# VectorE's preparation of a scan placed operation by operation, tiles normed in later rounds, one job place with its own banks

## What was changed

VectorE's preparation of a tile stood in blocks after `take_t` of some levels: both scans of a piece together, all of the centring of a piece together, both products of a key together. It is split into single operations, and two tables (one for tile 1, one for tiles 2 and 3) give each its place, after `take_x` ("x1" to "x5") or after `take_t` ("t1" to "t5") of a level. The reciprocals of the norm, three in a row before, are placed one by one in the same way, and the product that weighs `nb` leaves the job's spot. Tile 0 is normed from round 10 on (before: 6), tile 1 from round 12 on (before: 10). The job at spot 3 writes banks G[2:4] in place of G[0:2], and waits for the masking of the next cell instead of for the eviction of spot 2; the job at spot 4 writes G[0] or G[1] and waits for the eviction of spot 3. ScalarE's exponentials of the centres come two places later, and one of its deviations three levels later.

```diff
@@ -740,7 +740,7 @@
         return [(i, u) for i in range(2) for pair in zip(zero, one) for u in pair]
     SLOTS_JOB = 5
     PREP = {1: 0, 2: 4, 3: 8}
-    NORM = {0: 6, 1: 10, 2: 14}
+    NORM = {0: 10, 1: 12, 2: 14}
 
     def bufs(t):
         s = keep["wide"] if t % 2 == 0 else set1
@@ -870,8 +870,9 @@
         if p == TAIL:
             return [G[k % 4]]
         if k == 4:
-            return [G[2 + jobs(p, k).index(job)]]
-        return [G[1]] if job[0] in ("bonus", "gate") else G[0:2]
+            return [G[jobs(p, k).index(job)]]
+        two = G[2:4] if k == 3 else G[0:2]
+        return two[1:2] if job[0] in ("bonus", "gate") else two
 
     spot_of = {job: (p, k) for p in range(-1, TAIL + 1) for k in range(spots_of(p)) for job in jobs(p, k)}
 
@@ -971,7 +972,7 @@
 
         def normed(t, c):
             y = z[:, T_K + t, piece(c)]
-            eng.wait_ge(spread_v, 3 * t + c + 1)
+            eng.wait_ge(spread_v, 9 * t + 3 * c + 3)
             eng.tensor_tensor(y, y, gt[:, (3 * t + c) % 2], ALU.mult).then_inc(yn_p, 1)
             eng.wait_ge(yn_p, 9 * t + 3 * c + 1)
             eng.tensor_scalar(y, y, head(t, "ln_w"), head(t, "ln_b"), ALU.mult, ALU.add).then_inc(yn_p, 1)
@@ -990,7 +991,7 @@
                     bonus(t, ((3, 2), (3, 4), (3, 5)).index((r, q)))
             for t, base in NORM.items():
                 r = p - base
-                spots = ((2, 1), (2, 3), (3, 2))
+                spots = ((2, 2), (2, 4), (3, 3))
                 if (r, q) in spots:
                     normed(t, spots.index((r, q)))
 
@@ -1155,12 +1156,12 @@
                 spots = ((2, 2), (2, 3), (2, 4), (2, 5), (3, 1), (3, 2))
                 if (r, q) in spots:
                     j = spots.index((r, q))
-                    if j == 0:
+                    if j == 4:
                         centres(t)
                     exps(t, j // 2, j % 2)
             for t, base in NORM.items():
                 r = p - base
-                spots = ((0, 5), (1, 1), (2, 3))
+                spots = ((0, 5), (1, 4), (2, 3))
                 if (r, q) in spots:
                     deviation(t, spots.index((r, q)))
 
@@ -1228,35 +1229,42 @@
         k_a = par[:, PCOLS["head"][0] + HP["k_a"]:PCOLS["head"][1]:10]
         eng.tensor_scalar(ka1[:], k_a, -1.0, 1.0, ALU.mult, ALU.add).then_inc(par_v, 1)
 
-        def scans(t, c):
+        def scan(t, c, d):
             kr, kh, _ = bufs(t)
             eng.wait_ge(job_s, taken[("w", t, c)])
-            eng.tensor_tensor_scan(kh[:, 0, piece(c)], reset[:], kr[:, 0, 0, piece(c)], 0.0, ALU.mult, ALU.add).then_inc(span_v, 1)
-            eng.tensor_tensor_scan(kr[:, 1, 0, piece(c)], reset[:], kh[:, 1, piece(c)], 0.0, ALU.mult, ALU.add).then_inc(span_v, 1)
-
-        def centre(t, c):
+            src, dst = ((kr[:, 0, 0], kh[:, 0]), (kh[:, 1], kr[:, 1, 0]))[d]
+            eng.tensor_tensor_scan(dst[:, piece(c)], reset[:], src[:, piece(c)], 0.0, ALU.mult, ALU.add).then_inc(span_v, 1)
+
+        def sums_of(t, c):
             kr, kh, _ = bufs(t)
+            return kh[:, 0, piece(c)], kr[:, 1, 0, piece(c)]
+
+        def parts_of(c):
             NC = PIECE // CH
-            parts = ((0, 2, 1), (2, NC, 2)) if c == 0 else ((0, NC, c * NC + 2),)
+            return ((0, 2, 1), (2, NC, 2)) if c == 0 else ((0, NC, c * NC + 2),)
+
+        def halves(t, c):
             eng.wait_ge(span_v, 21 * t + 7 * c + 2)
             if t > 0:
                 eng.wait_ge(ec_s, t)
-            sums = (kh[:, 0, piece(c)], kr[:, 1, 0, piece(c)])
             for d in range(2):
-                for lo, hi, at in parts:
-                    ins = eng.tensor_scalar(ht[:, d, at + lo:at + hi], sums[d].rearrange("p (n c) -> p n c", c=CH)[:, lo:hi, CH - 1],
+                for lo, hi, at in parts_of(c):
+                    ins = eng.tensor_scalar(ht[:, d, at + lo:at + hi], sums_of(t, c)[d].rearrange("p (n c) -> p n c", c=CH)[:, lo:hi, CH - 1],
                                             0.5, None, ALU.mult)
             ins.then_inc(span_v, 1)
+
+        def centre(t, c, d):
             eng.wait_ge(span_v, 21 * t + 7 * c + 3)
-            for d in range(2):
-                for lo, hi, at in parts:
-                    s3 = sums[d].rearrange("p (n c) -> p n c", c=CH)[:, lo:hi]
-                    ins = eng.tensor_tensor(s3, s3, ht[:, d, at + lo:at + hi].unsqueeze(2).to_broadcast([P, hi - lo, CH]), ALU.subtract)
-                ins.then_inc(span_v, 1)
-            own = (kr[:, 0, 0, piece(c)], kh[:, 1, piece(c)])
-            for d in range(2):
-                eng.wait_ge(span_v, 21 * t + 7 * c + 4 + d)
-                eng.tensor_tensor(own[d], sums[d], own[d], ALU.subtract).then_inc(span_v, 1)
+            for lo, hi, at in parts_of(c):
+                s3 = sums_of(t, c)[d].rearrange("p (n c) -> p n c", c=CH)[:, lo:hi]
+                ins = eng.tensor_tensor(s3, s3, ht[:, d, at + lo:at + hi].unsqueeze(2).to_broadcast([P, hi - lo, CH]), ALU.subtract)
+            ins.then_inc(span_v, 1)
+
+        def own(t, c, d):
+            kr, kh, _ = bufs(t)
+            x = (kr[:, 0, 0, piece(c)], kh[:, 1, piece(c)])[d]
+            eng.wait_ge(span_v, 21 * t + 7 * c + 4 + d)
+            eng.tensor_tensor(x, sums_of(t, c)[d], x, ALU.subtract).then_inc(span_v, 1)
 
         def invert(t):
             eng.wait_ge(job_s, taken[("ks", t, 0)])
@@ -1265,7 +1273,6 @@
             eng.reciprocal(rt[:], rt[:]).then_inc(par_v, 1)
 
         def unit(t, c):
-            nb = bufs(t)[2]
             kx = z[:, T_K + t, piece(c)]
             eng.wait_ge(kd_p, 3 * t + c + 1)
             eng.wait_ge(job_p, order_pe[("kb", t, c)])
@@ -1273,24 +1280,29 @@
             for m, b in enumerate(bank_of("kb", t, c)):
                 eng.scalar_tensor_tensor(k3[:, :, m], k3[:, :, m], head(t, "k_k"), b[:, 0:PIECE // 2].rearrange("p (b x) -> p b x", x=CH),
                                          ALU.mult, ALU.mult).then_inc(job_v, 1)
+
+        def weigh(t, c):
+            nb = bufs(t)[2]
+            kx = z[:, T_K + t, piece(c)]
             eng.wait_ge(job_v, taken[("kb", t, c)])
             eng.wait_ge(rate_s, 3 * t + c + 1)
             eng.scalar_tensor_tensor(nb[:, :, piece(c)], nb[:, :, piece(c)], -1.0, kx.unsqueeze(1).to_broadcast([P, 2, PIECE]),
                                      ALU.mult, ALU.mult).then_inc(unit_v, 1)
 
-        def spread(t, c):
-
-            x = gt[:, (3 * t + c) % 2]
+        def spread(t, c, j):
+
+            x = gt[:, (3 * t + c) % 2, j * P:(j + 1) * P]
             eng.wait_ge(job_s, taken[("var", t, c)])
-            for j in range(3):
-                ins = eng.reciprocal(x[:, j * P:(j + 1) * P], x[:, j * P:(j + 1) * P])
-            ins.then_inc(spread_v, 1)
-
-        def keys(t, c):
+            eng.reciprocal(x, x).then_inc(spread_v, 1)
+
+        def key_nb(t, c):
             _, kh, nb = bufs(t)
             eng.wait_ge(exp_s, 3 * t + c + 1)
             eng.wait_ge(unit_v, 3 * t + c + 1)
             eng.tensor_tensor(nb[:, :, piece(c)], nb[:, :, piece(c)], kh[:, :, piece(c)], ALU.mult)
+
+        def key_kh(t, c):
+            _, kh, _ = bufs(t)
             eng.tensor_tensor(kh[:, :, piece(c)], kh[:, :, piece(c)], kdt[:, :, piece(c)], ALU.mult).then_inc(khnb_v, 1)
 
         def factors(t):
@@ -1399,24 +1411,35 @@
             for name, t, c in jobs(p, k):
                 take_job(name, t, c)
 
-        def between(p, q):
+
+        FIRST = {(0, "t1"): ("s00",), (0, "t2"): ("s01",), (0, "x3"): ("h0", "c00"), (0, "x4"): ("c01", "o00", "o01"),
+                 (0, "x5"): ("s10",), (0, "t5"): ("inv", "s11"), (1, "t1"): ("h1", "c10", "c11"), (1, "t2"): ("o10",), (1, "x3"): ("o11", "s20"),
+                 (1, "x4"): ("s21",), (1, "x5"): ("h2", "c20"), (2, "t1"): ("c21", "o20"), (2, "t2"): ("o21",), (2, "x3"): ("u0",),
+                 (2, "x4"): ("n0",), (2, "x5"): ("u1",), (2, "t5"): ("u2",), (3, "t1"): ("k0",), (3, "t2"): ("n1",), (3, "x3"): ("k1",),
+                 (3, "t3"): ("f", "n2"), (3, "x4"): ("k2",)}
+        LATER = {(0, "t5"): ("inv", "s00"), (1, "t1"): ("s01",), (1, "t2"): ("h0", "c00"), (1, "x3"): ("c01", "o00"), (1, "x4"): ("o01", "s10"),
+                 (1, "x5"): ("s11",), (1, "t5"): ("h1", "c10"), (2, "t1"): ("c11", "o10"), (2, "t2"): ("o11",), (2, "x3"): ("s20",),
+                 (2, "x4"): ("s21", "u0"), (2, "x5"): ("h2", "c20", "c21"), (2, "t5"): ("o20", "o21"), (3, "x1"): ("u1",), (3, "t1"): ("n0", "k0"),
+                 (3, "t2"): ("n1",), (3, "x3"): ("k1",), (3, "t3"): ("f", "u2"), (3, "x4"): ("n2", "k2")}
+        SPREAD = {(1, "x5"): (0, 0), (1, "t5"): (0, 1), (2, "x1"): (0, 2), (2, "t1"): (1, 0), (2, "t2"): (1, 1), (2, "x3"): (1, 2),
+                  (3, "x1"): (2, 0), (3, "t1"): (2, 1), (3, "t2"): (2, 2)}
+
+        def prepare(t, what):
+            if what == "inv":
+                invert(t)
+            elif what == "f":
+                factors(t)
+            else:
```

(44 more changed lines are left out.)

## The program it belongs to

```python
def step(s, inp):
    r_t, w_t, k_t, v_t, kk_t, b_t = inp
    sa = jnp.einsum('bhvk,bhk->bhv', s, kk_t)
    s = (s * w_t[:, :, None, :] - sa[..., None] * b_t[:, :, None, :]
         + v_t[..., None] * k_t[:, :, None, :])
    y = jnp.einsum('bhvk,bhk->bhv', s, r_t)
    return s, y
...
kk = kk / jnp.maximum(jnp.sqrt(jnp.sum(kk * kk, axis=-1, keepdims=True)), 1e-12)
k_dir = heads(k[:, :, None, :] * (1.0 + (a - 1.0) * k_a))
s_f, y_f = wkv_scan(s0[:, 0], rh, wh[:, :, 0], k_dir[:, :, 0], vh, kk, kk * ah[:, :, 0], False)
s_b, y_b = wkv_scan(s0[:, 1], rh, wh[:, :, 1], k_dir[:, :, 1], vh, kk, kk * ah[:, :, 1], True)
y = y_f + y_b
mu = jnp.mean(y, axis=-1, keepdims=True)
var = jnp.mean(jnp.square(y - mu), axis=-1, keepdims=True)
y = ((y - mu) * lax.rsqrt(var + GN_EPS)).reshape(b, t, D_RWKV) * ln_x_w + ln_x_b
y = (y + bonus.reshape(b, t, D_RWKV)) * g
```

## Baseline

| | |
|---|---|
| median of 3 runs | 2867.88 us (2864.88 to 2871.5) |
| the profiled execution | 2875.62 us, its span 2873.8 us |
| TensorE matmul (PE) busy | 2589.7 us, 90% of the span |
| VectorE (DVE) busy | 1171.9 us, 41% |
| ScalarE (ACT) busy | 536.9 us, 19% |
| GpSimd (POOL) busy | 529.2 us, 18% |
| stretch 417 to 1000 us (the rounds of the scan): PE, DVE, ACT, POOL busy | 442.67, 364.39, 233.91, 272.70 of 583.00 us |
| the same stretch: granted TensorE clock, share of full speed | 0.89 |

### Profiler output for the unedited kernel

How to read it: one execution, slowest core, us unless ns; L and a number is a source line. 1 busy time by engine, 2 the same in 40 slices (tenths; PEclk the granted TensorE clock), 3 DMA queues, 4 the chain that set the end, 5 groups by cost and what they waited for, 6 DMA issues and landing times.

```text
span 2873.8 us, 70828 instructions
## 1 busy us (share of the span) xinstructions
PE 2589.7 (90%) x30912; PEld 2289.2 (80%) x30912; DVE 1171.9 (41%) x3086; ACT 536.9 (19%) x1291; POOL 529.2 (18%) x553
## 2 busy tenths in 40 slices
PE   5998967687778879939999999999999999999997
PEld 3554536676657754529999999999999999999997
DVE  1499655656676553333322322332133213322313
ACT  4000053444443322410000000000000000000002
POOL 0684003535355330000000000000000000000001
PEclk7999977898999999959999999999999999999999
DMA  6332210000001005148768776877777687768766
GB/s 216 108 103 88 88 42 5 5 4 7 3 6 40 6 8 212 66 164 306 282 241 312 275 265 244 304 275 265 281 279 279 252 314 273 264 237 312 275 258 235
DMA packets 227175, 517.25 MB, mean 180 GB/s; under 512 B 9961, under 2 KB 33769, under 8 KB 226866
## 3 DMA queue, kind: packets, MB, share of 16 engines
q1 hardware_dynamic: 215298, 478.49, 45.2%
q0 software_dynamic: 8064, 21.83, 3.1%
q10 hardware_dynamic: 3632, 14.19, 1.3%
HBM read 488.15 MB, written 26.33 MB: 179 GB/s over the span
## 4 chain that ended last, share of the span: by engine, by line
PE 54%; DVE 1%; ACT 0%; DMA 0%; issue 0%; POOL 0%; ACTq 0%; DVEq 0%; POOLq 0%
PE ps_h L2505 35%; PE ps_ye L2515 17%; PE ps_i L2476 1%; PE ps_te L2483 1%; PE ps_te L2494 0%; DVE wide L2449 0%; DVE after L2359 0%; ACT after L2254 0%; DVE before L2358 0%; DMA prow<-probsT 0%; DMA xp<-h,idx_p 0%; PE ps_i L2477 0%; DVE same L2360 0%; DVE hot L2369 0%; PE ps_i L2484 0%
## 5 line engine op out<-in xcount | busy, mean ns | idle before, releaser
L2505 PE MATMUL ps_h<-xT,w1c 128*128 128x144 f32 x4096 | 546.8, 287 | 1.3 <-ACT xT L2232 1.3
L2505 PE MATMUL ps_h<-xT,w3c 128*128 128x144 f32 x4096 | 543.6, 286 | 0.0
L2505 PEld LDWEIGHTS ps_h<-xT,w1c 128*128 128x128 f32 x4096 | 520.3, 191 | 1.7 <-ACT xT L2232 1.7
L2505 PEld LDWEIGHTS ps_h<-xT,w3c 128*128 128x128 f32 x4096 | 519.0, 190 | 0.0
L2515 PE MATMUL ps_ye<-he,w2c 128*128 128x144 f32 x4096 | 512.1, 286 | 0.0
L2515 PEld LDWEIGHTS ps_ye<-he,w2c 128*128 128x128 f32 x4096 | 505.9, 190 | 0.0
L2419 DVE TENSOR_TENSOR u<-ps_h,sig 128x144 f32<-128x144 f32 x256 | 78.8, 308 | 808.4 <-ACT sig L2266 808.4
L565 PE MATMUL front_bank<-wide,win 128*128 128x384 f32 x912 | 301.2, 493 | 2.0 <-DVE wide L448 2.0
L2266 ACT ACTIVATE sig<-ps_h 128x144 f32<-128x144 f32 x256 | 74.4, 291 | 1204.2 <-PE ps_h L2505 1193.7
L565 PEld LDWEIGHTS front_bank<-wide,win 128*128 128x128 f32 x912 | 175.0, 193 | 130.2 <-issue 7.6
L944 POOL TENSOR_TENSOR lm<-cell,cst 128x256 f32<-128x256 f32 x216 | 160.3, 761 | 373.5 <-DVE cell L1308 256.1
(11 more groups left out here) (306 smaller groups left out, 3006.3 us busy)
## 6 DMA issues: line engine op xcount, KB each, us to landing
w1c<-in_w SPq DMA_DIRECT2D x64, 2048.0 KB, 8.1
w3c<-in_w SPq DMA_DIRECT2D x64, 2048.0 KB, 13.1
w2c<-in_w SPq DMA_DIRECT2D x64, 2048.0 KB, 13.4
ada<-in_ada_w SPq DMA_DIRECT2D x24, 1024.0 KB, 8.3
win<-in_w_in SPq DMA_DIRECT2D x19, 512.0 KB, 4.1
prow<-probsT ACTq DMA_DIRECT2D x16, 576.0 KB, 7.2
z<-in_x_all SPq DMA_DIRECT2D x3, 1536.0 KB, 16.8
acc<-wide SPq DMA_DIRECT2D x9, 512.0 KB, 2.7
```

The source lines that it names most:

```text
L2505: ins = eng.matmul(ps_h[g % 2][:, off:off + SLOTS], w[:, b, k, f * P:(f + 1) * P], xT[:, k], start=(k == 0), stop=(k == KT - 1))
```

## A guess before measuring

The scan's back-and-forth path between TensorE and VectorE was taken as the bound, every round following the last; 30 us plus 3 us saved, less 5 us back, gives 28 us: 2840 us forecast, between 2815 and 2864.

## On the chip

The kernel now needs 1.2% less time.

| | before | after |
|---|---|---|
| median | 2866.66 us (4 runs, 2864.88 to 2871.5) | 2834.19 us (4 runs, 2830.81 to 2837.55) |
| the profiled execution's span | 2873.8 us | 2831.7 us |

The ratio is 0.9881, 95% interval 0.9868 to 0.9894 (the quotient of the two medians, 0.9887, lies inside it): faster by 32.5 us. The two profiled executions lie further apart than the medians, 42.1 us, because the one of before was a longer one (2875.62 us against the median of 2866.66). Differences between the two traces are therefore a little larger than what the change is worth; where a verdict hangs on a size, the ratio is used.

The account below looks back on a forecast made before the run.

Parts of the forecast that it names:

- The blocks stand in the path between TensorE and VectorE: Scan rounds: VectorE's preparation blocks delay its takes while TensorE waits; matmuls idle 36.9 us (first take) and 8.2 us (second).
- Half of the pieces go where VectorE waits anyway: Scan rounds: half the pieces, about 1 us each, go behind a level's first take, where VectorE waits for TensorE.
- Two thirds of the 45.1 us of waits are saved, 30 us: Scan rounds: pieces of 1 us fit most waits, saving 30 us of TensorE's 45.1 us idle for both takes.
- The sum as a whole: Whole kernel: 30 us and 3 us saved, 5 us back, giving 28 us, all of it on the path.
- The job with its own banks saves 3 us: Scan rounds: the job with its own banks saves a wait for ScalarE, put at 3 us.
- The norm moves into rounds in which VectorE is mostly idle: The norm of two tiles moves from rounds with preparation to light rounds with VectorE mostly idle; no separate size given.
- 5 us come back as new waits: Scan rounds: new waits for ScalarE's exponentials and the later deviation, plus a longer light round, cost 5 us.
- The two waits that were named: VectorE's small operations wait for ScalarE's exponentials, TensorE for the later deviation; both within the 5 us back.
- Ten small delays a round come to more, 2882 us: Twelve rounds, rival: half of 120 places delay takes 0.7 us each, giving about 2882 us; chance of slower 0.09.

## Looking back

### Why the prediction was right

The kernel became faster by 32.5 us (2866.66 to 2834.19 us, ratio 0.9881); 28 us had been forecast, and the range of 2815 to 2864 us holds the time. In a level TensorE and VectorE hand a product back and forth: VectorE's first take follows TensorE's first product, its second take the second one.

**The main cause.** The gain is VectorE's preparation, cut into single operations and placed behind both takes of a level. The kernel before with this part alone (and the later places of ScalarE and GpSimd) has the same ratio, 0.9881 (0.9858 to 0.9903); the kernel after with the operations put back into their blocks falls back to 0.9982 (0.9969 to 0.9994). In the trace TensorE's waits for the first take of a level fell from 40.2 to 7.3 us over the rounds of the scan.

**"The blocks stand in the path between TensorE and VectorE": right.** Of the 42.1 us between the two traces its rounds 1 to 17 lost 41.4 us, and what follows them lasts 1832.6 us in both. Of the 9.1 us that a round with preparation (round 2) lasted longer than a light one, part was forecast to stay as TensorE's own work; round 2 lost 8.1 of them, but other rounds lost much less.

**"Half of the pieces go where VectorE waits anyway": right, and needed.** With single operations behind second takes alone the ratio is 0.9959 (0.9945 to 0.9973), and TensorE still waits 34.1 us for the first take. With uncut blocks behind first takes it is 0.9973 (0.9959 to 0.9987), and the wait appears at the second take (37.8 us). Both together give 0.9881, a gain of 1.19% against 0.41% and 0.27%, more than the two summed, and both of these have in them the 0.18% that is left with the old blocks. The Trainium skill, "Perfetto Trace Analysis", section "Optimizing Scalar/DVE Operations", says that where VectorE is not saturated but makes other engines idle, breaking up its instructions may let work end sooner. What was broken up here is blocks of instructions and no instruction (VectorE ran 895 in the rounds before and 882 after), so no run shows that rule itself; for blocks the runs agree in direction (0.9959 with the cut alone), and add that the cut paid fully only with the pieces on both sides of the exchange.

**"Two thirds of the 45.1 us of waits are saved, 30 us": close, but it was not the whole price.** Over all of the rounds the waits for both takes fell from 49.7 to 14.6 us, by 71%. What the sum had no term for is the clock. Round 1 was granted 0.92 of full speed before and 1.00 after, that is, before it spent part of its time at the lower of TensorE's two levels (1.2 GHz, against 2.4 GHz). The clock fell behind the idle times. Before, TensorE stood idle 2.23 us ahead of 496.26 us, and from 497 to 500 us it was granted 0.50, where it had been granted 1.00 up to 496.5 us; later in the round it stood idle 4.83 us, and the 32 matmuls behind that took 1.13 us; after, the same 32 took 0.64 us. On TensorE's timeline, before and after:

```profile
508.56 1.13 PE L1499 MATMUL bank<-tw,xw 64*64 64x64 f32 x32 [4.83 <-DVE xw L1315]
...
499.73 0.64 PE L1526 MATMUL bank<-tw,xw 64*64 64x64 f32 x32
```

And these two stretches (length, then PE, PEld, DVE, ACT and POOL busy, the granted clock, here 0.50 and 1.00, DMA share and GB/s):

```profile
508.50:509.76 1.26, 1.13 (x32) 0.95 (x32) 0.39 (x3) 0.00 (x0) 1.26 (x2) 0.50 0.00 0
...
499.70:500.96 1.26, 1.02 (x60) 0.85 (x52) 1.23 (x3) 0.92 (x3) 1.18 (x3) 1.00 0.06 13
```

In rounds 1 to 17 TensorE's busy time fell by 13.7 us with the same number of matmuls. How much of those lay on the path was not measured.

**The sum as a whole: near, and in part by luck.** Its terms were 30 us saved, 3 us saved and 5 us back. In the traces, over the same stretch as the waits, those for both takes fell by 35.1 us and those for ScalarE's evictions by 7.1 us, while 9.8 us came back as waits for GpSimd and 5.3 us as time in which TensorE waited for nothing that the profile shows. TensorE's idle time fell by 26.9 us in all, near the 28 us forecast, but each of the three terms was too small; and its busy time, for which the sum had no term, fell by 15.2 us. Together they are the 42.1 us between the two traces; the medians lie 32.5 us apart.

**"The job with its own banks saves 3 us": not shown.** The waits for ScalarE's evictions fell from 10.1 to 3.0 us, but with the old banks put back the ratio is 0.9893 (0.9875 to 0.9910), within the uncertainty of the whole change's. What the traces show is that such a wait was replaced: the own banks took 6.4 us from the waits for ScalarE and put 7.4 us on those for GpSimd (26.5 us with the old banks, 33.9 us with the own ones), and between two kernels with the norm early it is 5.6 us less and 6.0 us more (one trace of each).

**"The norm moves into rounds in which VectorE is mostly idle": moved, and worth nothing.** With the norm early again the ratio is 0.9872 (0.9854 to 0.9889). In its trace rounds 5 to 11 took 3.8 us more than after and rounds 12 to 17 took 7.6 us less. With the old banks the same pair of kernels, norm late and norm early (ratios 0.9893 and 0.9881), differs by 5.9 us less in rounds 5 to 11 and 4.6 us more in rounds 12 to 17. The step that failed is that VectorE's idle time in the light rounds is free: they got longer by about as much as the loaded rounds gained.

**"5 us come back as new waits": too small, and mostly not where forecast.** The two waits that were named came to about 1 us: VectorE waits 0.7 us for ScalarE's exponentials, and TensorE 0.5 us more for the norm's deviation, which ScalarE now makes later. The light rounds 12 to 17, without preparation, got 6.8 us longer. And GpSimd, which the prediction left out as not touched, ends more of TensorE's waits: 33.9 us for its masks and key products, where it was 24.1. That is not the split's doing, with which alone they are 23.2 us. Rounds 6, 7, 8, 10 and 11 gained only 7.9 us together; the longest single wait of TensorE in rounds 7 and 11 is for GpSimd's masks, 5.2 and 5.4 us (6.2 and 6.6 us before). That these rounds would gain the rest without it was not tried.

**"Ten small delays a round come to more, 2882 us": did not happen.** The waits for the second take went from 9.5 to 7.3 us, and the longest that is left for a first take is 1.1 us (4.8 before).

### What to carry to other kernels

Where two engines hand a product back and forth, look on the timeline for work of one engine that stands ahead of a take while the other engine waits, and cut it until each piece fits into the wait that is there on either side; here cutting alone gave 0.41% and moving alone 0.27%, both together 1.19%. Work that is moved from a loaded stage into one that looks idle need not be free there; here the move of the norm made the light rounds longer and brought nothing that could be measured. A wait that is taken away can come back under another name: here 6.4 us less for ScalarE were 7.4 us more for GpSimd. Count the slower clock behind an idle time as part of its price (here 1.13 us for 32 matmuls in place of 0.64 us).

### What the runs showed of the hardware

Beside a GpSimd operation a single operation of VectorE took two to four times as long as elsewhere, 2.24 us in place of 0.95 us and 2.06 us in place of 0.54 us. In the kernel with the operations behind second takes alone, VectorE and GpSimd at the end of round 1:

```profile
502.94 2.24 DVE L1236 TENSOR_TENSOR_SCAN set<-reset,set 128x384 f32<-128x384 f32 x1
...
508.13 2.06 DVE L1260 TENSOR_TENSOR set<-set,ht 128x384 f32<-128x384 f32 x1
```

```profile
502.55 1.82 POOL L956 TENSOR_TENSOR kdt<-kdt,z 128x768 f32<-128x768 f32 x1 [11.49 <-ACT kdt L1044]
504.32 1.38 POOL L945 TENSOR_TENSOR lm<-cell,cst 128x256 f32<-128x256 f32 x1
...
507.95 1.82 POOL L956 TENSOR_TENSOR kdt<-kdt,z 128x768 f32<-128x768 f32 x1
```

The scan takes 0.95 us elsewhere (488.64 us in the kernel after), and one subtraction of the centre 0.54 us (654.90 us in the kernel after, nearly all of it while GpSimd was idle); here they began while GpSimd's product ran and ended 0.8 and 0.4 us after it did. The mask at 504.32 us, 0.73 us elsewhere, took 1.38 us beside the scan. The Trainium skill, "SBUF — State Buffer", section "SBUF: two separate sides", says that a VectorE operation with two inputs in SBUF and a GpSimd operation that reads SBUF exclude each other for the length of the instruction. These rows agree with it; no run isolates it. A piece of 0.95 us fits into a wait of a microsecond, and one of 2.24 us does not.
